# The second three-branch layer's memory rows, turned inside the first layer's last down chunk

## What was changed

The four groups of the second layer are turned in the last down chunk of the first layer, ahead of its panels 4, 6, 8 and 10 (`MEM_AT`). ScalarE and VectorE empty the banks at the same places of their programs, each after it has split the panels up to `LOOK` = 3 ahead of that point. VectorE copies the second layer's gains to `n2` at the start of that chunk (`gains`). The first layer's count of turned groups goes from 16 to 20. In the second layer only a wait for the turned groups is left ahead of panel 0, beside the turns of `h` ahead of panels 2 and 3, which are as before. The first layer's own memory rows are turned as before.

```diff
-PER_LAYER = dict(p=PANELS_B, g=30, t=16, n=2, h=0, s=16, a=6, r=16, v=8, o=6, u=6, k=10, va=0)
+MEM_AT = (4, 6, 8, 10)
+PER_LAYER = dict(p=PANELS_B, g=30, t=20, n=2, h=0, s=16, a=6, r=16, v=8, o=6, u=6, k=10, va=0)
...
@@ ScalarE @@
             for l in range(2):
                 w.layer(l)
                 last = 2 * PANELS_B
-                e.wait_ge(s_par, l + 1)
-                e.wait_ge(w.s.used, w.at("p", SLOTS))
-                for q in range(4):
-                    if l == 0:
+                if l == 0:
+                    e.wait_ge(s_par, 1)
+                    e.wait_ge(w.s.used, w.at("p", SLOTS))
+                    for q in range(4):
                         split_to(w, min(q + 1, LOOK))
-                    turned_group(w, q, lambda k: n2[:, k:k + 1], x2hi)
+                        turned_group(w, q, lambda k: n2[:, k:k + 1], x2hi)
...
                 for c in range(2):
+                    if l == 0 and c == 1:
+                        e.wait_ge(s_par, 2)
+                        for q, step in enumerate(MEM_AT):
+                            split_to(w, w.n["p"] + step + LOOK)
+                            turned_group(w, q, lambda k: n2[:, k:k + 1], x2hi)
                     chunk(w, 16, last)
...
@@ VectorE @@
+            def gains(l):
+
+                v.tensor_copy(n2[:, :], small[:, bass.ds(l * 24 + SM["norms2"][0], 24)]).then_inc(s_par, 1)
+                e.wait_ge(s_par, l + 1)
+
             for l in range(2):
                 w.layer(l)
                 last = 2 * PANELS_B
-                v.tensor_copy(n2[:, :], small[:, bass.ds(l * 24 + SM["norms2"][0], 24)]).then_inc(s_par, 1)
-                e.wait_ge(s_par, l + 1)
-                for q in range(4):
-                    if l == 0:
+                if l == 0:
+                    gains(0)
+                    for q in range(4):
                         split_to(w, min(q + 1, LOOK))
-                    turned_group(w, q, lambda k: n2[:, k:k + 1], (x2hi, x2lo))
-                    if l == 0 and q < 2:
-                        add_scattered(q, turns, 0, (SC, L[2:4])[q])
-                        if q == 0:
-                            e.drain().then_inc(s_res, 3)
-                if l == 0:
+                        turned_group(w, q, lambda k: n2[:, k:k + 1], (x2hi, x2lo))
+                        if q < 2:
+                            add_scattered(q, turns, 0, (SC, L[2:4])[q])
+                            if q == 0:
+                                e.drain().then_inc(s_res, 3)
...
                 for c in range(2):
                     if l == 1 and c == 1:
                         break
+                    if l == 0 and c == 1:
+                        gains(1)
+                        for q, step in enumerate(MEM_AT):
+                            split_to(w, w.n["p"] + step + LOOK)
+                            turned_group(w, q, lambda k: n2[:, k:k + 1], (x2hi, x2lo))
                     banks = chunk(w, 16, last)
...
@@ TensorE @@
             for l in range(2):
                 if l == 1:
                     w.layer(l)
-                    for q in range(3):
-                        turn_group(w, mbuf, q)
                 ahead = early(w, h, (s_res, l * 4 + 3))
 
                 def entry(panel):
+                    if l == 1:
+                        if panel == 0:
+                            e.wait_ge(w.s.tfree, w.at("t", 2))
+                        ahead(panel)
+                        return
                     if panel == 1:
                         turn_group(w, mbuf, 3)
...
                 ready = lambda i: e.wait_ge(s_l2, l * 16 + (i + 1))
                 chunk_tokens(w, fhi, flo, [2] * 16, before=ready)
+                def ready_turned(i):
+                    ready(i)
+                    if i in MEM_AT:
+                        turn_group(w, mbuf, MEM_AT.index(i))
                 if l == 0:
-                    chunk_tokens(w, fhi, flo, [2] * 16, before=ready)
+                    chunk_tokens(w, fhi, flo, [2] * 16, before=ready_turned)
```

## The computation

```python
def hybrid_layer(x, mem, pos, g_mix, w_in, w_pa, w_pb, w_pm, w_o, g_mem, w_mkv, g_mlp, w_up, w_down):
    h = rms_norm_2(x, g_mix)
    z = h @ w_in
    ...
    o_m = memory_attn(q_m * scale, rms_norm_2(mem, g_mem), w_mkv)
    y = (gates[:, :, 0] * (o_a @ w_pa) + gates[:, :, 1] * (o_b @ w_pb)
         + gates[:, :, 2] * (o_m @ w_pm))
    x = x + y @ w_o
    hm = rms_norm_2(x, g_mlp)
    x = x + jnp.square(jax.nn.relu(hm @ w_up)) @ w_down
    return x

for l in range(DEPTH):   # DEPTH = 2, x: 256 x 1024, mem: 256 x 1024, w_down: 4096 x 1024
    x = hybrid_layer(x, mem, pos, ...)
```

## The kernel as it stood

| | before |
|---|---|
| time, median of 3 runs | 2257.22 us (2255.88 to 2257.88) |
| the profiled execution: own time, span | 2257.37 us, 2255.6 us |
| TensorE matmul (PE) busy | 2195.3 us, 97% |
| TensorE weight load (PEld) busy | 1872.2 us, 83% |
| VectorE (DVE) busy | 1725.7 us, 77% |
| ScalarE (ACT) busy | 1408.7 us, 62% |
| mean granted TensorE clock | 0.993 of full speed |
| memory read | 550.77 MB, 245 GB/s over the span with the writes |

### Its profile

How to read it: one execution, slowest core, us unless ns; L and a number is a source line. 1 busy time by engine, 2 the same in 40 slices (tenths; PEclk the granted TensorE clock), 3 DMA queues, 4 the chain that set the end, 5 groups by cost and what they waited for, 6 DMA issues and landing times.

```text
span 2255.6 us, 36172 instructions
## 1 busy us (share of the span) xinstructions
PE 2195.3 (97%) x11690; PEld 1872.2 (83%) x11690; DVE 1725.7 (77%) x2252; ACT 1408.7 (62%) x1869; POOL 139.0 (6%) x142
## 2 busy tenths in 40 slices
PE   8999998899999999999999999999999999999998
PEld 7889986778888888888888888787889878788987
DVE  7956656599999999999999999866576546657654
ACT  4264444578787887878887878745545434564543
POOL 8400005020000000000000000000000000001000
PEclk9999999999999999999999999999999999999999
DMA  6235554169999999999999999753455646444654
GB/s 222 83 128 189 180 185 140 75 223 372 345 371 376 353 357 358 379 355 347 363 373 355 372 343 371 293 177 131 140 172 182 194 162 195 137 137 166 187 193 143
DMA packets 151631, 554.11 MB, mean 246 GB/s; under 512 B 16800, under 2 KB 16928, under 8 KB 151328
## 3 DMA queue, kind: packets, MB, share of 16 engines
q1 hardware_dynamic: 151024, 550.86, 68.5%
q10 hardware_dynamic: 432, 1.02, 0.1%
HBM read 550.77 MB, written 1.05 MB: 245 GB/s over the span
## 4 chain that ended last, share of the span: by engine, by line
PE 85%; issue 7%; DVE 4%; ACT 3%; DMA 0%; POOL 0%; DVEq 0%; ACTq 0%; POOLq 0%
PE L L1913 59%; PE L L1966 10%; PE L L2422 5%; PE TB L1981 2%; PE L L1930 2%; PE SC L2144 1%; PE L L2084 1%; DVE wlo L1103 1%; ACT SMX L726 1%; PE SC L2307 1%; PE SC L2315 1%; PE L L2194 1%; PE SC L2051 1%; ACT whi L630 0%; PE TB L2070 0%
## 5 line engine op out<-in xcount | busy, mean ns | idle before, releaser
L1103 DVE TENSOR_TENSOR wlo<-deep,whi 128x1024 fp32r<-128x1024 f32 x682 | 809.8, 1223 | 43.7 <-ACT whi L630 13.7
L630 ACT ACTIVATE whi<-deep 128x1024 fp32r<-128x1024 f32 x682 | 713.0, 1060 | 133.4 <-PE L L1913 130.0
L1103 DVE TENSOR_TENSOR wlo<-raw,whi 128x1024 fp32r<-128x1024 f32 x361 | 441.8, 1239 | 267.7 <-ACT whi L630 261.6
L630 ACT ACTIVATE whi<-raw 128x1024 fp32r<-128x1024 f32 x361 | 375.8, 1058 | 316.5 <-PE L L1913 184.3
L1913 PE MATMUL L<-whi,xhi 128*128 128x512 f32 (+1 forms) x1200 | 473.1, 394 | 4.2 <-DVE wlo L1103 2.4
L1913 PE MATMUL L<-whi,xlo 128*128 128x512 f32 (+1 forms) x1200 | 466.9, 389 | 0.0
L1913 PE MATMUL L<-wlo,xhi 128*128 128x512 f32 (+1 forms) x1200 | 466.5, 389 | 0.0
L1913 PEld LDWEIGHTS L<-whi,xhi 128*128 128x128 f32 x1200 | 225.8, 188 | 53.2 <-DVE wlo L1103 6.1
L1913 PEld LDWEIGHTS L<-whi,xlo 128*128 128x128 f32 x1200 | 225.7, 188 | 47.8
L1913 PEld LDWEIGHTS L<-wlo,xhi 128*128 128x128 f32 x1200 | 225.9, 188 | 44.6
L1913 PE MATMUL L<-whi,mhi 128*128 128x512 f32 x448 | 175.3, 391 | 0.0
(11 more groups left out here) (346 smaller groups left out, 3355.7 us busy)
## 6 DMA issues: line engine op xcount, KB each, us to landing
deep<-wm SPq DMA_DIRECT2D x679, 512.0 KB, 5.5
raw<-wm SPq DMA_DIRECT2D x249, 512.0 KB, 3.4
raw<-w SPq DMA_DIRECT2D x112, 512.0 KB, 4.2
mbuf<-mem SPq DMA_DIRECT2D x2, 1024.0 KB, 8.6
const<-const SPq DMA_DIRECT2D x1, 1312.0 KB, 8.6
out<-hn SPq DMA_DIRECT2D x2, 512.0 KB, 2.6
h<-x ACTq DMA_DIRECT2D x1, 512.0 KB, 4.9
h<-x SPq DMA_DIRECT2D x1, 512.0 KB, 4.7
```

The lines of the kernel that those rows point to most:

```text
L630: act(whi[:, p % SLOTS, :], slots[:, slot, :], ACT.Copy).then_inc(w.s.hi, 1)
L1103: v.tensor_tensor(wlo[:, p % SLOTS, :], slots[:, slot, :], whi[:, p % SLOTS, :].bitcast(F32), ALU.subtract).then_inc(w.s.lo, 1)
```

## A guess before measuring

TensorE was taken to set the pace where the change acts. Removing its boundary stop gains 6.54 us, less 1.76 us for the moved turns, so 4.78 us saved and 2252.4 us predicted, between 2251.0 and 2254.2 us.

## Timing with the edit

The kernel needs nearly the same time, 0.18% less.

| | before | after |
|---|---|---|
| time, median of 20 runs each | 2258.08 us (2255.70 to 2261.68) | 2254.80 us (2251.30 to 2259.47) |
| ratio of the times | | 0.9982, 95% interval 0.9976 to 0.9988 |
| profiled execution: own time, span | 2257.37 us, 2255.6 us | 2255.30 us, 2253.5 us |
| boundary stretch in the trace | 55.11 us | 50.55 us |

A forecast was written before the change was run, and what follows sets the result against it.

The forecast's parts named there:

- The chain behind the stop: Layer boundary: VectorE adds the last chunk to h, copies the gains, then the first bank is emptied; TensorE stands 2.92 us.
- The second price, the slow clock: Behind the boundary stop: granted clock averages 0.72 over 6 us, so slow matmuls cost again; counted within the 6.54 us.
- The price of the moved turns: Last down chunk: four turns moved, not saved; TensorE pays 0.44 us each, 1.76 us, between the down panels.
- 6.54 us: Second layer's panel 2 reached at 1853.92 instead of 1860.46; holds the wait, the slow clock and all four turns.
- 4.78 us: Whole saving at the layer boundary: 6.54 us gained less 1.76 us for the moved turns.
- No delay of the panels by the added copies: Last down chunk: emptying adds 0.85 us on ScalarE, 0.89 on VectorE to alternate panels; TensorE should see none of it.
- The prediction's other outcome, 2259.4 us: Last down chunk: delayed splits make TensorE wait out both copies, 1.74 us four times, adding 7.0 us; slower given 0.04.
- one panel's idle time of 1.49 us: Last down chunk: VectorE idles 1.49 us in each 2.72 us panel, and the added emptying fits within that.

## Review

### Why the prediction was right, and where it missed

**What the change removes is a stop of TensorE at the layer boundary, worth 2.92 us of waiting and 1.55 us of slow clock in the profiled execution.** Before the change TensorE could not turn the third group of memory rows until VectorE had emptied the first bank, and VectorE came to that only after adding the last down chunk to `h` and copying the gains. Afterwards the first matmul of the second layer follows the last down matmul by 0.22 us. The stretch from the end of the first down chunk to the second layer's third panel fell from 55.11 to 50.55 us, and the two costs sum to 4.47 of these 4.56 us. The four turns themselves are not saved; they cost TensorE about the same in either place.

**The chain behind the stop: right.** The prediction read it as adding to `h`, then copying the gains, then ScalarE's and VectorE's emptying. With only the copy of the gains moved ahead, the wait fell from 2.92 to 1.77 us, the clock stayed at 1.00 in that one execution, and the stretch fell by 2.73 us; what was left of the wait still ended on VectorE behind the adding. With the gains copied ahead and only two of the four groups moved, the stretch was 50.55 us, as with all four: what mattered was that the bank which the third turn needs, and the rows which the first panels read, were ready before the boundary. Moving the last two groups bought nothing and cost nothing.

**The second price, the slow clock: right, though its size is not fixed.** The prediction read a granted clock of 0.72 behind the stop as a second cost, and counted it in full as gained. Matmuls behind the stop came at 0.43 us instead of 0.227, the step from 2.4 to 1.2 GHz. With the pause filled by spare matmuls the granted clock held at 1.00 and the stretch was 53.56 us, with the same moment for the third turn: 1.55 us of the 55.11 were slow clock. In a second execution of the kernel before, the wait was again 2.92 us, but the slow phase cost 2.78 us and the stretch was 56.34 us, 5.79 more than after the change. The prediction took one execution's figure for the kernel's; that its size fits the average of the runs was luck (their interval of 2.7 to 5.4 us holds 4.56 us, but not 5.79).

The Trainium skill says on its page TensorE: Matmul & The Clock Gate, in the section Loop structure matters more than you think, that matmuls which follow one another stay warm (at full clock), and that VectorE's copy out of PSUM between output tiles does not break that. The trace agrees: the granted clock is 1.00 across the boundary after the change, while VectorE adds the chunk out of PSUM to `h`. The Trainium skill's counterexample in that section is a long wait for a DMA ahead of the matmuls, which sends the clock to half. The stop here was no wait for a DMA: the clock was at half behind 2.92 us of waiting for VectorE.

**The price of the moved turns: too low by a ninth.** The prediction took 0.44 us a group from the chain of waits, 1.76 us for four, off the 6.54 us by which it saw the second layer's third panel come earlier. With the turns left out, and the copies on ScalarE and VectorE kept, the stretch was 48.57 us instead of 50.55: 0.495 us a group, 1.98 us. The chain books only the 0.44 us of the turn itself; in the trace after, the 24 matmuls between two turns take 5.49 to 5.50 us and not 5.44, since the ones behind a turn come at 0.23 us. Why they do is open: with the turns gone and the emptying kept no matmul was slowed, but the emptying then came about 2 us earlier against the matmuls, so it is not ruled out. This 0.22 us is the whole difference between the 4.78 us that the prediction summed and the 4.56 us that the trace shows.

**No delay of the panels by the added copies: right.** The prediction's other outcome, 2259.4 us, needed TensorE to wait out ScalarE's and VectorE's copies four times. After the change no wait of TensorE lies in the last down chunk or in the first panels of the second layer, and from the turn of `h` to the end the kernel takes 395.18 us against 395.14. But the copies do not fit into one panel's idle time of 1.49 us, as the prediction had it. VectorE waits 1.66 us for ScalarE, then does its 0.88 us, and takes the next panel's remainder late and without a pause; the idle time of the next panel, 0.88 us, is what is left. TensorE does not wait for this, with panels split up to three ahead.

**The time.** Over 20 runs of each kernel the ratio is 0.9982 (0.9976 to 0.9988), 4.1 us with 2.7 to 5.4: the 4.56 us of the trace and the 4.78 us forecast both lie in the interval. The forecast 2252.4 us stood on a median of 2257.22 us for the kernel before, from 3 runs; that times 0.9982 is 2253.2 us, within the range of 2251.0 to 2254.2. The median after, 2254.80 us, lies above this range: over 20 runs the median before was 2258.08, 0.86 us higher than the one that the forecast stood on, and the medians lie only 3.28 us apart. The saving of 0.18% is just short of 0.2%, which the prediction had put slightly on the other side; the interval holds both sides.

### What to carry to other kernels

- Moving work on the limiting engine does not make it cheaper: a group's turn cost 0.495 us inside the last down chunk of the first layer, and 0.49 us at the head of the second layer. The gain is the wait that goes, plus the slow clock behind that wait: 2.92 and 1.55 of the 4.56 us here.
- When an engine stops at a stage boundary, look in the *other* engines' programs for what stands ahead of the piece it waits for. Moving one copy of 24 columns from behind the adding of a chunk was worth 2.73 us of the 4.56 in one execution, in which the clock did not fall; with the first two groups moved as well it was all of it.
- For a change of some 0.2%, compare the same marks in both traces. The spans differed by 2.1 us, since the execution after was already 2.41 us late ahead of the changed code.

### What the runs showed of the hardware

- The same wait of 2.92 us in the same kernel cost 1.55 us of slow clock in one execution and 2.78 us in another (against 53.56 us of stretch with the wait filled by spare matmuls); a wait of 1.77 us at the same place, in one execution, left the granted clock at 1.00.
- A spare matmul of plain 32-bit floats, 256 columns wide, shows as two records and takes 0.43 us (12 of them 24 records and 5.2 us); the rounded 512-column matmuls of the panels take 0.227 us each.
- Matmuls behind a turn come at 0.23 us instead of 0.227 for a while, so a group's turn that the chain books with 0.44 us costs 0.495; the cause is open.
